# Moving each RMSNorm, and the final store, into per-block hooks of the stage before it

## The diff under test

`emit_norm_T` is split into `begin_norm` (picks one of two slots of `gB` and loads the gain) and `norm_block` (statistics, scaling, transposes and copies of one block of four tiles). Each stage takes a `hook` that it calls for a block once it has emitted the last add to that block of `h`. The hook of a stage is the next stage's `norm_block`; the hook of the last one is `final_block`, which scales a block into two 4 KB per-partition staging buffers and stores it tile by tile. In the convolution the four hooks come one after another at the end of the stage. The next gain is loaded at the start of a stage, ahead of the stage's own instructions. The memory's statistics move to columns 16 and 17.

```diff
+        def begin_norm(gain_src):
             g = gslot[0] % 2
             gslot[0] += 1
             load_gain(g, gain_src)
-            for tt in range(NT):
+            return g
+
+        def block_rstd(blk):
+            c0 = blk * 4
+            for tt in range(c0, c0 + 4):
                 norm_stats(h[:, tt, :], tt, [("h", tt)])
-            norm_rstd(NT)
-            for tt in range(NT):
+            P.op("act", lambda e: e.activation(out=stat[:, 1, c0:c0 + 4], in_=stat[:, 0, c0:c0 + 4], func=AF.Sqrt, bias=RMS_EPS, scale=1.0 / D), reads=[("ss", c) for c in range(c0, c0 + 4)], writes=[("sd", blk)])
+            P.op("dve", lambda e: e.reciprocal(out=stat[:, 2, c0:c0 + 4], in_=stat[:, 1, c0:c0 + 4]), reads=[("sd", blk)], writes=[("rstd", blk)])
+
+        def norm_block(blk, g):
+            block_rstd(blk)
+            for tt in range(blk * 4, blk * 4 + 4):
                 s = tt % 2
...
+        fin_stage = [ABuf(arena, ARENA_B - 16384 + i * 4096, D, F32) for i in range(2)]
+        fin_i = [0]
+
+        def final_block(blk, g, sq_i):
+            block_rstd(blk)
+            for tt in range(blk * 4, blk * 4 + 4):
+                fs = fin_stage[fin_i[0] % 2]
+                fin_i[0] += 1
+                P.op("dve", lambda e, tt=tt, fs=fs: e.scalar_tensor_tensor(out=fs.ap, in0=h[:, tt, :], scalar=stat[:, 2, tt:tt + 1], in1=gB[:, g, :], op0=ALU.mult, op1=ALU.mult),
+                     reads=[("h", tt), ("rstd", blk), ("gB", g)], writes=fs.keys())
+                P.op("sp", lambda e, tt=tt, fs=fs: e.dma_start(out=y_d[sq_i, tt * 128:(tt + 1) * 128, :], in_=fs.ap), reads=fs.keys(), writes=[("y", sq_i, tt)], dma=True)
...
                     if pending[0] is not None:
                         outproj(*pending[0])
+                        if pending[0][0] == NG - 1:
+                            hook(pending[0][1])
                     pending[0] = (g, blk, a)
...
             outproj(*pending[0])
+            hook(pending[0][1])
...
                         add_to_h(tt, half, b)
+                hook(blk)
...
+            for blk in range(NB):
+                hook(blk)
...
                     yield
+                if hd == KC - 1:
+                    hook(blk)
...
+                g0 = begin_norm(seq_stages[0][0])
+                for blk in range(NB):
+                    norm_block(blk, g0)
+                for i, (gsrc, emit_fn) in enumerate(seq_stages):
+                    if i + 1 < len(seq_stages):
+                        gn = begin_norm(seq_stages[i + 1][0])
+                        hk = lambda blk, gn=gn: norm_block(blk, gn)
                     else:
...
+                        hk = tail_hook_factory()
+                    emit_fn(hk)
```

More of the change, by code:

```diff
@@ L316, in norm_rstd @@
             P.op("dve", lambda e: e.reciprocal(out=stat[:, 2, 0:n], in_=stat[:, 1, 0:n]), reads=["sd"], writes=["rstd"])
-        def emit_norm_T(gain_src):
+        def begin_norm(gain_src):
             g = gslot[0] % 2
@@ L321, in emit_norm_T @@
             load_gain(g, gain_src)
-            for tt in range(NT):
+            return g
+        def block_rstd(blk):
+            c0 = blk * 4
+            for tt in range(c0, c0 + 4):
                 norm_stats(h[:, tt, :], tt, [("h", tt)])
-            norm_rstd(NT)
-            for tt in range(NT):
+            P.op("act", lambda e: e.activation(out=stat[:, 1, c0:c0 + 4], in_=stat[:, 0, c0:c0 + 4], func=AF.Sqrt, bias=RMS_EPS, scale=1.0 / D), reads=[("ss", c) for c in range(c0, c0 + 4)], writes=[("sd", blk)])
[3 more added lines that the diff above has]
+            for tt in range(blk * 4, blk * 4 + 4):
                 s = tt % 2
                 P.op("dve", lambda e, tt=tt, s=s: e.scalar_tensor_tensor(out=hn_tok[:, s, :], in0=h[:, tt, :], scalar=stat[:, 2, tt:tt + 1], in1=gB[:, g, :], op0=ALU.mult, op1=ALU.mult),
-                     reads=[("h", tt), "rstd", ("gB", g)], writes=[("hn_tok", s)])
+                     reads=[("h", tt), ("rstd", blk), ("gB", g)], writes=[("hn_tok", s)])
                 b = P.bank()
@@ L351, in add_to_h, with emit_ffn @@
                  reads=psk(b) + [("h", tt)], writes=[("h", tt)])
-        def emit_ffn(which, layer):
+        def emit_ffn(which, layer, hook):
             win = ffn_win_d[which][layer]
@@ L416, in emit_ffn, with emit_xattn @@
             outproj(*pending[0])
-        def emit_xattn(layer):
+            hook(pending[0][1])
+        def emit_xattn(layer, hook):
             wq_d = xa_wq_d[layer]
@@ L513, in emit_xattn, with emit_conv @@
                         add_to_h(tt, half, b)
-        def emit_conv():
+                hook(blk)
+        def emit_conv(hook):
             CV.reset()
@@ L618, in emit_conv, with emit_hgrn @@
                         add_to_h(tt, half, b)
-        def emit_hgrn():
+            for blk in range(NB):
+                hook(blk)
+        def emit_hgrn(hook):
             CV.reset()
@@ L786, in build @@
                 for mt in range(2):
-                    norm_stats(memt[:, mt, :], mt, memt_buf.keys())
-                norm_rstd(2)
+                    norm_stats(memt[:, mt, :], 16 + mt, memt_buf.keys())
+                P.op("act", lambda e: e.activation(out=stat[:, 1, 16:18], in_=stat[:, 0, 16:18], func=AF.Sqrt, bias=RMS_EPS, scale=1.0 / D), reads=[("ss", 16), ("ss", 17)], writes=[("sd", "m")])
+                P.op("dve", lambda e: e.reciprocal(out=stat[:, 2, 16:18], in_=stat[:, 1, 16:18]), reads=[("sd", "m")], writes=[("rstd", "m")])
                 for mt in range(2):
                     s = mt % 2
-                    P.op("dve", lambda e, mt=mt, s=s, g=g: e.scalar_tensor_tensor(out=hn_tok[:, s, :], in0=memt[:, mt, :], scalar=stat[:, 2, mt:mt + 1], in1=gB[:, g, :], op0=ALU.mult, op1=ALU.mult),
-                         reads=memt_buf.keys() + ["rstd", ("gB", g)], writes=[("hn_tok", s)])
+                    P.op("dve", lambda e, mt=mt, s=s, g=g: e.scalar_tensor_tensor(out=hn_tok[:, s, :], in0=memt[:, mt, :], scalar=stat[:, 2, 16 + mt:17 + mt], in1=gB[:, g, :], op0=ALU.mult, op1=ALU.mult),
+                         reads=memt_buf.keys() + [("rstd", "m"), ("gB", g)], writes=[("hn_tok", s)])
                     b = P.bank()
@@ L797, in build @@
                     P.op("dve", lambda e, mt=mt, b=b: e.tensor_copy(out=memnT[:, :, mt * 128:(mt + 1) * 128], in_=psb16(b).rearrange("p (c t) -> p c t", t=128)), reads=psk(b), writes=["memnT"])
+            seq_stages = []
             for layer in range(2):
                 if "ffn1_%d" % layer in stages:
-                    emit_norm_T(ffn_norm_d[0][layer])
-                    emit_ffn(0, layer)
+                    seq_stages.append((ffn_norm_d[0][layer], lambda hook, layer=layer: emit_ffn(0, layer, hook)))
@@ L802, in build @@
                 if "mix_%d" % layer in stages:
-                    emit_norm_T(mix_norm_d[layer])
-                    if layer == 0:
-                        emit_hgrn()
-                    else:
[L807 to L827, removed]
+                    seq_stages.append((mix_norm_d[layer], (lambda hook: emit_hgrn(hook)) if layer == 0 else (lambda hook: emit_conv(hook))))
@@ new lines, in build, with store_block @@
+                if "xattn_%d" % layer in stages:
+                    seq_stages.append((xa_norm_d[layer], lambda hook, layer=layer: emit_xattn(layer, hook)))
+                if "ffn2_%d" % layer in stages:
+                    seq_stages.append((ffn_norm_d[1][layer], lambda hook, layer=layer: emit_ffn(1, layer, hook)))
+            has_final = "final" in stages
+            def store_block(blk, sq_i=sq_i):
+                for tt in range(blk * 4, blk * 4 + 4):
+                    P.op("sp", lambda e, tt=tt: e.dma_start(out=y_d[sq_i, tt * 128:(tt + 1) * 128, :], in_=h[:, tt, :]), reads=[("h", tt)], writes=[("y", sq_i, tt)], dma=True)
@@ new lines, in tail_hook_factory @@
+            def tail_hook_factory():
+                if has_final:
+                    gf = begin_norm(fin_norm_d)
+                    return lambda blk, gf=gf, sq_i=sq_i: final_block(blk, gf, sq_i)
+                return store_block
+            if not seq_stages:
+                hk = tail_hook_factory()
+                for blk in range(NB):
+                    hk(blk)
+            else:
+                g0 = begin_norm(seq_stages[0][0])
+                for blk in range(NB):
+                    norm_block(blk, g0)
[3 more added lines that the diff above has]
+                        hk = lambda blk, gn=gn: norm_block(blk, gn)
+                    else:
+                        hk = tail_hook_factory()
+                    emit_fn(hk)
```

## What the kernel has to compute

```python
mem_n = rms_norm(mem, mem_norm)
h = x
for layer in range(DEPTH):
    h = h + 0.5 * swiglu_ffn(rms_norm(h, ffn1_norm[layer]), ffn1_w_in[layer], ffn1_w_out[layer])
    hn = rms_norm(h, mix_norm[layer])
...
    if layer % N_MIXERS == 0:
        mixed = hgrn2_mixer(hn, hgrn_w_in[j], hgrn_head_norm[j], hgrn_w_out[j], lower_bounds[j])
    else:
        mixed = conformer_conv_mixer(hn, conv_w_in[j], conv_b_in[j], conv_dw[j], conv_dw_b[j],
                                     conv_ln_g[j], conv_ln_b[j], conv_w_out[j], conv_b_out[j])
    h = h + mixed.astype(h.dtype)
    h = h + memory_cross_attention(rms_norm(h, xattn_norm[layer]), mem_n,
                                   xattn_wq[layer], xattn_wkv[layer], xattn_wo[layer])
    h = h + 0.5 * swiglu_ffn(rms_norm(h, ffn2_norm[layer]), ffn2_w_in[layer], ffn2_w_out[layer])
return rms_norm(h, final_norm)
```

## Baseline

| | |
|---|---|
| time, median of 2 runs | 8805.61 us (8802.8 to 8808.42) |
| time of the profiled execution | 8843.28 us |
| its span (slowest core) | 8841.7 us |
| spans of the 8 cores | 8775.1 to 8841.7 us |
| TensorE matmul busy | 6604.7 us, 75% |
| VectorE busy | 4756.6 us, 54% |
| ScalarE busy | 2021.6 us, 23% |
| GpSimd busy | 943.7 us, 11% |
| mean granted TensorE clock, core 1 | 0.852 |
| chain that ended last | TensorE 65%, VectorE 17%, ScalarE 8%, issue 6%, DMA 2% |
| transposes of the norms (L331) | x2048, 258.9 us busy, TensorE idle 446.7 us before them |

### Its profile

One profiled execution on the slowest core, in us unless ns is written; L12 is line 12 of the kernel. 1 busy time (PEld: TensorE's weight loads), 2 busy tenths in 40 slices (PEclk: granted clock), 3 DMA queues, 4 the chain that ended last, 5 costly groups with the idle time before them and its releaser, 6 DMA issues.

```text
span 8841.7 us, 94086 instructions; the slowest of 8 cores (8775.1 to 8841.7 us)
## 1 busy us (share of the span) xinstructions
PE 6604.7 (75%) x31144; PEld 3042.2 (34%) x31144; DVE 4756.6 (54%) x6056; ACT 2021.6 (23%) x3321; POOL 943.7 (11%) x653
## 2 busy tenths in 40 slices
PE   4995555689898755579949855557898977556798
PEld 2443222334443322234424422223444433222343
DVE  3565555556666344456646655554566653444566
ACT  1014444221211111221121244441112121112211
POOL 0001111000001322100000011100000022220000
PEclk9897777789999877789979877768999988777899
DMA  4311110222221200212242111111222211002122
GB/s 82 35 22 15 13 13 7 41 39 41 34 37 15 34 0 0 41 22 36 29 117 39 22 13 12 13 20 27 43 35 39 37 20 22 0 0 41 28 38 53
DMA packets 367536, 258.90 MB, mean 29 GB/s; under 512 B 113857, under 2 KB 330945, under 8 KB 367072
## 3 DMA queue, kind: packets, MB, share of 16 engines
q0 software_dynamic: 346560, 205.55, 17.8%
q1 hardware_dynamic: 20512, 47.35, 1.8%
HBM read 441.61 MB, written 16.78 MB: 52 GB/s over the span
## 4 chain that ended last, share of the span: by engine, by line
PE 65%; DVE 17%; ACT 8%; issue 6%; DMA 2%; SPq 1%; POOL 0%; DVEq 0%; ACTq 0%; POOLq 0%
PE ps L386 28%; PE ps L401 13%; PE ps L589 6%; DVE arena L583 3%; PE ps L511 3%; PE ps L562 3%; PE ps L752 3%; PE ps L470 2%; DVE hn_tok L327 2%; DVE arena L492 2%; DVE arena L744 2%; PE ps L660 2%; PE ps L331 2%; PE ps L616 1%; DVE arena L727 1%
## 5 line engine op out<-in xcount | busy, mean ns | idle before, releaser
L386 PE MATMUL ps<-arena 128*128 128x512 bf16 x11264 | 2522.7, 383 | 0.0
L403 DVE SCALAR_TENSOR_TENSOR h<-ps,h 128x512 f32<-128x512 f32 x2816 | 1842.5, 686 | 151.4 <-DVE h L403 5.5
L386 PEld LDWEIGHTS ps<-arena 128*128 128x128 bf16 x11264 | 1110.7, 99 | 1353.8 <-issue 104.4
L401 PE MATMUL ps<-arena 128*128 128x512 bf16 x5632 | 1287.4, 382 | 1.2 <-DVE h L403 0.5
L389 DVE TENSOR_TENSOR arena<-ps,arena 128x512 bf16<-128x512 f32 x704 | 487.0, 692 | 1278.1 <-PE ps L386 1210.6
L388 ACT ACTIVATE arena<-ps 128x512 bf16<-128x512 f32 x704 | 420.4, 597 | 3182.5 <-PE ps L386 2938.4
L401 PEld LDWEIGHTS ps<-arena 128*128 128x128 bf16 x5632 | 553.9, 98 | 678.4 <-issue 53.4
L589 PE MATMUL ps<-arena 128*128 128x512 bf16 x1984 | 562.2, 452 | 220.8 <-DVE arena L583 220.8
L350 DVE TENSOR_TENSOR h<-ps,h 128x512 f32<-128x512 f32 x704 | 468.6, 688 | 328.6 <-PE ps L511 186.2
L331 PE MATMUL ps<-ident,hn_tok 128*128 128x128 bf16 x2048 | 258.9, 306 | 446.7 <-DVE hn_tok L327 442.5
L660 PE MATMUL ps<-arena 128*128 128x512 bf16 x1536 | 516.2, 496 | 0.0
(11 more groups left out here) (135 smaller groups left out, 5202.9 us busy)
## 6 DMA issues: line engine op xcount, KB each, us to landing
arena<-ffn_w_in POOLq DMA_DIRECT2D x176, 512.0 KB, 7.3
arena<-ffn_w_out POOLq DMA_DIRECT2D x88, 512.0 KB, 5.2
h<-x SPq DMA_DIRECT2D x8, 2048.0 KB, 30.8
arena<-hgrn_w_in POOLq DMA_DIRECT2D x64, 256.0 KB, 6.7
arena<-xattn_wkv POOLq DMA_DIRECT2D x16, 1024.0 KB, 11.7
y<-h SPq DMA_DIRECT2D x8, 2048.0 KB, 7.7
arena<-xattn_wq POOLq DMA_DIRECT2D x8, 1024.0 KB, 22.9
arena<-xattn_wo POOLq DMA_DIRECT2D x8, 1024.0 KB, 20.1
```

The costliest lines, as they stand in the source:

```text
L386: P.op("pe", lambda e, bb=bb, ga=ga, k=k, j=j: e.matmul(psb(bb), lhsT=wiv[:, ga, k, j * 128:(j + 1) * 128], rhs=hnT[:, k, blk * 512:(blk + ...
L401: P.op("pe", lambda e, bo=bo, j=j, t4=t4, half=half: e.matmul(psb(bo), lhsT=actv[:, j, t4 * 128:(t4 + 1) * 128], rhs=wov[:, j, half * 512: ...
L403: P.op("dve", lambda e, bo=bo, tt=tt, half=half: e.scalar_tensor_tensor(out=h[:, tt, half * 512:(half + 1) * 512], in0=psb(bo), scalar=0.5 ...
```

## On the chip

Slower: a run takes 2.6% more time than it did.

The change makes the kernel slower: 9182.99 us median of 11 runs (9064.4 to 9874.41) against 8974.47 us median of 10 (8802.8 to 9651.5); the ratio is 1.0258, with a 95% interval from 1.0169 to 1.0346. That it is slower is clear; whether by more than 2% the interval leaves open. In many executions of either kernel the cores of one die (four of the eight), or of both, were granted a lower TensorE clock, so the ratio is that of the executions in which neither die was, and all other times in this document are those of the slowest core of a die that kept a mean granted clock of 0.85 or more: about 8800 us before and 9064 us after (9059 to 9072), 264 us apart.

The account below looks back on a forecast made before the run. TensorE, taking instructions in program order, was held to bound the kernel. Losses of 172 us per sequence, 344 for two, less about 18 twice at the ends, plus some 10, were put at net plus 310: 9110 us, range 8980 to 9220.

Parts of the forecast that it names:

- The terms as stated: Whole kernel: 172 us lost per sequence, 344 for two; ends give back about 18 twice, less some 10; net plus 310.
- A block's cost behind an FFN: Norm hook of one block after an FFN: about 18 us, as the last add ends 7 us behind the matmuls.
- the rows that I cited: Profile rows given for the last add after an FFN ending 7 us behind the matmuls.
- Two FFN boundaries: Stage boundaries after an FFN, other than FFN to convolution: plus 20 to 26 us each, 44 per sequence.
- 30 us for two boundaries: Two boundaries after cross-attention: plus 11 us each for four block stalls and some 4 for activation tables, 30 per sequence.
- weight loads that the long gap used to hide: Weight loads formerly covered by the long gap at a stage boundary: plus 12 us per sequence.
- HGRN and the convolution: These two stages: plus 15 us for HGRN and 11 for the convolution, per sequence.
- FFN to convolution: Worst boundary: bias load and GpSimd's adds, 51.4 us, wait for the last norm block; three blocks' stalls, 55; plus 60.
- The end of a sequence: Final norm and stores: 12 of 16 scalings and part of the stores leave the tail, gaining about 18 us twice.
- VectorE waiting on two staging buffers: Final scaling and stores: VectorE stalls on two staging buffers, some 10 us off the gain at the sequence ends.

## Review

### Why the prediction was right, and where its terms were off

**The outcome and its cause were right.** I forecast slower by about 310 us, since the transposes of a block stand in TensorE's order right behind the block's out-projection and ahead of the next block's matmuls. It got slower by 264 us. The main cause is shown: with all norm work left in its per-block form, and only the transposes and the last two scalings of a block queued behind the next block's matmuls, the kernel took 8877 to 8890 us on four dies (8910 and 8922 on two more) against 9064, so some 175 to 185 of the 264 us hang on that place. With the norms put back in one piece behind each stage, and only the final hook kept, it took 8802 to 8818 us against 8793 to 8813 for the kernel before. The reason is one chain: last add, square, table load, square root, reciprocal, scaling, transpose. It was paid once per boundary and cost TensorE 5.7 us behind cross-attention and 12.1 behind an FFN. Now it is paid four times, 5.6 us each behind cross-attention and 7.7 behind an FFN (5.5 at the last block), with 6.3 us for the four tiles behind it. A boundary behind cross-attention had one stop of 38.1 us and has four that sum to 47.7; one behind an FFN had 44.5 and has 54. The stops make up some 85 of the 122 us that a sequence lost, and what is left over is put down, by subtraction, to a slower restart behind them and to weights that arrive later.

The working was less exact than its result. The terms as stated add up to plus 318 us (172 twice, less 36, plus 10), not 310.

**A block's cost behind an FFN was over-sized.** I took 18 us, from a last add 7 us behind the matmuls (the rows that I cited give 8.5); it is 14.0 us. I had read the end of the matmuls from the chain of waits, which holds only the piece of the out-projection that lay on the chain. The timeline of the kernel before shows that its FFN ends with two out-projections in a row:

```profile
4419.52 1.05 ACT L312 ACTIVATE junk<-h 128x1024 bf16<-128x1024 f32 x1
...
4420.39 7.34 PE L401 MATMUL ps<-arena 128*128 128x512 bf16 x32
...
4421.33 11.22 DVE L403 SCALAR_TENSOR_TENSOR h<-ps,h 128x512 f32<-128x512 f32 x16
...
4435.12 1.04 ACT L312 ACTIVATE junk<-h 128x1024 bf16<-128x1024 f32 x1
...
4436.33 1.28 ACT L315 ACT_TABLE_LOAD   x1
```

TensorE ends at 4427.7 and the adds at 4432.6, so the lag was 4.8 us even there; behind the single out-projection of a hook it is 3.0 (2308.3 to 2311.3). The 12.1 us behind an FFN came from another queue: 16 squares on ScalarE, 1.04 us each, which could start only behind the last SiLU and ended 3.7 us behind the last add. Blocks of four squares are what the change really saves, 12.1 against 7.7 us, and I had not counted it. Two FFN boundaries cost 29 us per sequence, where I said 44.

**The slow restart behind a stop had no term.** I gave cross-attention 30 us for two boundaries, and 12 to weight loads that the long gap used to hide; together they cost 45. The stops account for 19 of it. In the first layer the wait for the key and value weights grew from 14.3 to 23.6 us: before, the query weights had landed within the gap (the DMA share was 0.00 from 1585 to 1600 us); now they are still under way when the last of the key and value weights are asked for, and the DMA engines are busy from 1570 to 1609 us without a break. The remaining 16 us or so are, by this subtraction, mainly the restart: over the 11 to 18 us behind a stop the mean granted clock is 0.87 to 0.96, part of the time at 1.2 and not 2.4 GHz, and in the FFN a block's matmuls take 11.0 to 12.6 us against 10.4. HGRN and the convolution cost 6.6 and 6.9 us, where I said 15 and 11.

**FFN to convolution was right in kind and wrong in size.** I said that the bias in the shared gain slot would delay GpSimd's adds and that the boundary would lose 60 us; it lost 34. The adds did wait 14.5 us for that load, but took 36.8 us and not 51.4. With the bias in the free slot the kernel got only about 18 us faster for both sequences. Three stops of 14 us, less the 12.6 us by which the last gap shrank, make up 29.5 us of the loss. I had missed that the late adds no longer run beside VectorE's scalings and so are shorter.

**The end of a sequence went the other way.** I expected both ends together to give back some 26 us; they cost about 18 (14.7 at the change of sequence; 2.9 at the end of the second, as the kernel with whole norms and the final hook showed). I had allowed 10 us for VectorE waiting on two staging buffers, but missed where it waits: in the middle of the FFN's last pass, ahead of the next block's product. VectorE stood 27.9 us for stores in the whole run. With eight buffers these waits vanished and the kernel got 17 us faster, not the 30 to 40 I then expected, since the four scalings of a block, 4.9 us, still stand ahead of that product. Even so the two ends then only came out even with before; the gain that I forecast for the tails did not show.

So the over-sized terms inside a sequence (172 expected, 122 measured) and the end of the sequences, wrong in sign, offset each other in part (344 expected and 244 measured for both sequences, 26 given back expected and 18 lost measured), and that the total came out closer than its parts is luck. In the kernel with late transposes 17 us remained in the first sequence. HGRN was 7.0 us over before, the FFN with the gap ahead of the convolution 14.9 and the convolution 7.6, while the two cross-attentions and the other two FFNs were together 12.2 under. That was not taken apart further.

The Trainium skill says on the page PSUM — Partial Sum Buffer, in the section "Engine vs sequencer instructions", that matmuls start and complete in program order, and that the queues of the other compute engines are strictly first in, first out. The trace agrees: in each of these stops TensorE waits for the scaled tile (551.0 us in all) with matmuls queued behind that do not need it, and moving the transposes and two scalings of a block took some 175 to 185 us away.

### What to carry to other kernels

Emitting work earlier overlaps nothing if the engine that should be filled takes its instructions in order and the new work's own wait stands ahead of the work that could fill it. Split a hook: queue its statistics at once, and the part for the busy engine one block later, when its input is already there. And a store buffer that an in-order engine waits for must be counted at the place in that engine's order where the wait falls, not at the end of the kernel.

### What the runs showed of the hardware

GpSimd's adds (both inputs in SBUF, 128x1024 f32) took 3.3 us each beside VectorE's scalings and 2.3 us without them. By line, GpSimd's adds before and after (the three times are minimum, median and maximum in ns):

```profile
L543 POOL TENSOR_TENSOR h<-h,gB x32: 2333/3324/3327, 2842.3 to 7267.3; 128x1024 f32<-128x1024 f32 x32
```

```profile
L567 POOL TENSOR_TENSOR h<-h,gB x32: 2329/2332/2340, 2910.5 to 7568.8; 128x1024 f32<-128x1024 f32 x32
```

VectorE lost as well: its 256 scalings into `hn_tok` were busy for 347.6 us before and 316.9 after. That is why the adds, started later but alone, ended sooner behind the FFN's last matmul, at 52.2 us and not 63.3. The Trainium skill says on the page SBUF — State Buffer, in the section "SBUF: two separate sides", that a VectorE operation with two SBUF inputs and a GpSimd operation that reads SBUF shut each other out for a whole instruction. The trace agrees in that both engines lose, by about 1 us per pair of operations (over 32 adds VectorE's scalings took 30.7 us longer, and an add took 3.32 us and not 2.33).
